# Inverse roots of four kinds of norm as a power on GpSimd, and two norms tile by tile

### What does this kernel compute?

```python
def rmsnorm(x, g):
    x32 = x.astype(F32)
    y = x32 * lax.rsqrt(jnp.mean(x32 * x32, axis=-1, keepdims=True) + EPS)
    return (y * g.astype(F32)).astype(x.dtype)
...
def head_norm_gate(o, g, gate):
    b, h, l, d = o.shape
    o = rmsnorm(o.transpose(0, 2, 1, 3), g).reshape(b, l, h * d)
    return o.astype(gate.dtype) * jax.nn.silu(gate)
...
def hybrid_layer(x_ctx, x_lat, mod_ctx, mod_lat, p, lb_f, lb_b, cos, sin, need_ctx):
    ...
    h_lat = modulate(rmsnorm(x_lat, p['g_pre_mix']), sh_l, sc_l)           # first norm
    y_ctx, y_lat = token_mixer(h_ctx, h_lat, p, lb_f, lb_b, cos, sin, need_ctx)
    x_lat = x_lat + gt_l * rmsnorm(y_lat, p['g_post_mix'])                 # norm behind the output product
    f_lat = ec_moe(modulate(rmsnorm(x_lat, p['g_pre_ffn']), shf_l, scf_l), # norm ahead of the experts
                   p['w_router'], p['w_exp_gate'], p['w_exp_up'], p['w_exp_down'])
    x_lat = x_lat + gtf_l * rmsnorm(f_lat, p['g_post_ffn'])                # last norm
    # the same for the context tokens, in the first layer only
```

### Which lines change?

For the first norm, the head norms, the two norms around the residual sum in the middle of a layer and the last norm, ScalarE now scales inside the square, and GpSimd adds epsilon and raises to the power -0.5. The first and the last norm hand over each tile by itself. In the middle norm each half of a tile is squared when its own half of the output product is done. On GpSimd the head norm's root (`end_pool`) stands behind each mixer's own work and ahead of the next mixer's. The wait for the stores of a layer's end moves behind the next layer's first norm, and in the last layer it stays at the end.

```diff
--- before.py
+++ after.py
@@ -128,6 +128,7 @@
     put("head_ones", np.kron(np.eye(2), np.ones((HD, HD))))
     put("sel", (u % 32 == t[:, 0:EXPERTS]))
     put("eps", np.full((P, 1), EPS))
+    put("half", np.full((P, 1), -0.5))
     f32 = np.ascontiguousarray(np.concatenate(cols, 1))
     return f32, at
 
@@ -772,10 +773,7 @@
                     act.wait_ge(sem("post_done"), NT * (L - 1) + i + 1)
                 else:
                     act.wait_ge(sem("x_loaded"), 16 * NT)
-                ins = nc.scalar.activation(XN(i), XF(i), ACT.Square, accum_out=stat[:, i:i + 1])
-            achain(ins)
-            achain(nc.scalar.activation(stat[:, 8:8 + NT], stat[:, 0:NT], ACT.Ln, bias=eps_col, scale=1.0 / D))
-            nc.scalar.activation(stat[:, 16:16 + NT], stat[:, 8:8 + NT], ACT.Exp, scale=-0.5).then_inc(sem("rstd"), 1)
+                nc.scalar.activation(XN(i), XF(i), ACT.Square, scale=D ** -0.5, accum_out=stat[:, i:i + 1]).then_inc(sem("squared"), 1)
 
         def norm_act(act, L):
             for i in range(NT):
@@ -791,9 +789,31 @@
                                            bias=modv[:, k, s:s + 1], scale=modv[:, 8 + k, s:s + 1])
             ins.then_inc(sem("n1_evac_act"), 1)
 
+        def squared(L):
+
+            return sum(NT + 3 * len(out_tiles(L2)) for L2 in range(L))
+
+        def mid_squared(L, q, second):
+
+            return squared(L) + NT + 2 * q + 1 + second
+
+        def post_squared(L, q):
+
+            return squared(L) + NT + 2 * len(out_tiles(L)) + q + 1
+
+        def rsqrt_pool(out, mean):
+
+            pchain(nc.gpsimd.tensor_tensor(out, mean, eps_col.to_broadcast([P, out.shape[1]]), ALU.add))
+            return nc.gpsimd.tensor_tensor(out, out, tab("half").to_broadcast([P, out.shape[1]]), ALU.pow)
+
+        def norm_rstd_pool(pool, L):
+            for i in range(NT):
+                pool.wait_ge(sem("squared"), squared(L) + i + 1)
+                rsqrt_pool(stat[:, 16 + i:17 + i], stat[:, i:i + 1]).then_inc(sem("rstd"), 1)
+
         def norm_scale_dve(dve, L):
-            dve.wait_ge(sem("rstd"), 3 * L + 1)
             for i in range(NT):
+                dve.wait_ge(sem("rstd"), squared(L) + i + 1)
                 nc.vector.tensor_scalar(XN(i), XF(i), stat[:, 16 + i:17 + i], None, ALU.mult).then_inc(sem("xn_done"), 1)
 
         def norm_dve(dve, L):
@@ -1136,11 +1156,13 @@
             for hf in range(2):
                 a, b = hf * nt // 2, (hf + 1) * nt // 2
                 act.wait_ge(sem("osum"), ended("osum", L, g) + b)
-                nc.scalar.activation(sq[:, a:b], O[:, a:b], ACT.Square).then_inc(sem("sq"), 1)
-            act.wait_ge(sem("ss"), ended("ss", L, g) + 1)
-            achain(nc.scalar.activation(small[:, 96:96 + 4 * nt], small[:, 64:64 + 4 * nt], ACT.Ln, bias=eps_col, scale=1.0 / HD))
-            nc.scalar.activation(small[:, 128:128 + 4 * nt], small[:, 96:96 + 4 * nt], ACT.Exp, scale=-0.5).then_inc(sem("rs"), 1)
+                nc.scalar.activation(sq[:, a:b], O[:, a:b], ACT.Square, scale=HD ** -0.5).then_inc(sem("sq"), 1)
             evac_y_act(act, L, g)
+
+        def end_pool(pool, L, g):
+            nt = len(out_tiles(L))
+            pool.wait_ge(sem("ss"), ended("ss", L, g) + 1)
+            rsqrt_pool(small[:, 128:128 + 4 * nt], small[:, 64:64 + 4 * nt]).then_inc(sem("rs"), 1)
 
         def evac_y_act(act, L, g):
             tiles = out_tiles(L)
@@ -2340,6 +2362,12 @@
                 cols = M[:, i, SLOTW * half:SLOTW * half + SLOTW]
                 nc.gpsimd.tensor_tensor(cols, cols, MP[r % 2], ALU.add).then_inc(sem("merge_sum"), 1)
             for q, i in enumerate(out_tiles(L)):
+                st = stat[:, 8 * (q % 2):8 * (q % 2) + 8]
+                pool.wait_ge(sem("squared"), mid_squared(L, q, 0))
+                pchain(nc.gpsimd.tensor_tensor(st[:, 2:3], st[:, 0:1], st[:, 1:2], ALU.add))
+                rsqrt_pool(st[:, 4:5], st[:, 2:3]).then_inc(sem("rstd"), 1)
+                pool.wait_ge(sem("squared"), mid_squared(L, q, 1))
+                rsqrt_pool(st[:, 7:8], st[:, 5:6]).then_inc(sem("rstd"), 1)
                 pool.wait_ge(sem("xg_done"), mid_before(L) + q + 1)
                 pool.dma_start(xn_ffn[L][tok_tile(q), :], XN(i)).then_inc(sem("mid_stored"), 16)
 
@@ -2364,21 +2392,17 @@
                 ins.then_inc(sem("m_turn_evac"), 1)
             for q, i in enumerate(out_tiles(L)):
                 b = 2 * (q % 2)
-                act.wait_ge(sem("jobs_done"), plan.job_no[L, "out", i, 1])
                 st = stat[:, 0:16].rearrange("p (b c) -> p b c", b=2)[:, q % 2, :]
                 if q >= 2:
                     act.wait_ge(sem("mid_done"), mid_before(L) + q - 1)
-                junk = ME[q % 2]
                 for hb in range(2):
-                    achain(nc.scalar.activation(junk, ps(b + hb), ACT.Square, accum_out=st[:, hb:hb + 1]))
-                achain(nc.scalar.activation(st[:, 2:3], st[:, 0:1], ACT.Identity, bias=st[:, 1:2]))
-                achain(nc.scalar.activation(st[:, 3:4], st[:, 2:3], ACT.Ln, bias=eps_col, scale=1.0 / D))
-                nc.scalar.activation(st[:, 4:5], st[:, 3:4], ACT.Exp, scale=-0.5).then_inc(sem("mid_rstd"), 1)
+                    act.wait_ge(sem("jobs_done"), plan.job_no[L, "out", i, hb])
+                    ins = nc.scalar.activation(ME[hb], ps(b + hb), ACT.Square, scale=D ** -0.5, accum_out=st[:, hb:hb + 1])
+                ins.then_inc(sem("squared"), 1)
 
                 act.wait_ge(sem("mid_done"), mid_before(L) + q + 1)
-                achain(nc.scalar.activation(XN(i), XF(i), ACT.Square, accum_out=st[:, 5:6]))
-                achain(nc.scalar.activation(st[:, 6:7], st[:, 5:6], ACT.Ln, bias=eps_col, scale=1.0 / D))
-                achain(nc.scalar.activation(st[:, 7:8], st[:, 6:7], ACT.Exp, scale=-0.5))
+                nc.scalar.activation(XN(i), XF(i), ACT.Square, scale=D ** -0.5, accum_out=st[:, 5:6]).then_inc(sem("squared"), 1)
+                act.wait_ge(sem("rstd"), mid_squared(L, q, 1))
                 nc.scalar.activation(XN(i), XF(i), ACT.Copy, scale=st[:, 7:8]).then_inc(sem("xg_done"), 1)
 
         def merge_dve(dve, L):
@@ -2390,7 +2414,7 @@
                 nc.vector.tensor_tensor(MP[r % 2], ME[r % 2], ps(2 + r % 2), ALU.mult).then_inc(sem("merge_prod"), 1)
             for q, i in enumerate(out_tiles(L)):
                 s, b = (0 if i < CT else 1), 2 * (q % 2)
-                dve.wait_ge(sem("mid_rstd"), mid_before(L) + q + 1)
+                dve.wait_ge(sem("rstd"), mid_squared(L, q, 0))
                 if q == 0:
                     dve.wait_ge(sem("x_loaded"), 16 * (NT + mid_before(L) + len(out_tiles(L))))
                     dve.wait_ge(sem("row_evac"), before(L, "row_evac") + 8)
@@ -2789,28 +2813,34 @@
             pool.wait_ge(sem("xeT_ready"), EXPERTS * (L + 1))
             for hf, q, i in halves(L):
                 pool.dma_start(XN(i), ffn[L][tok_tile(q), :]).then_inc(sem(f"ffn_loaded{hf}"), 16)
-            for hf, q, i in halves(L):
+            def store(q, i):
                 pool.wait_ge(sem("post_done"), mid_before(L) + q + 1)
                 dst = x_end[tok_tile(i), :] if L < DEPTH - 1 else out[0, tok_tile(i - CT), :]
                 pool.dma_start(dst, XF(i)).then_inc(sem("end_stored"), 16)
-            pool.wait_ge(sem("end_stored"), 16 * (mid_before(L) + len(out_tiles(L))))
+
+            for hf, q, i in halves(L):
+                pool.wait_ge(sem("squared"), post_squared(L, q))
+                rsqrt_pool(stat[:, 16 + q:17 + q], stat[:, q:q + 1]).then_inc(sem("rstd"), 1)
+                if q >= 2:
+                    store(q - 2, i - 2)
+            for hf, q, i in halves(L)[-2:]:
+                store(q, i)
+            if L == DEPTH - 1:
+                pool.wait_ge(sem("end_stored"), 16 * (mid_before(L) + len(out_tiles(L))))
 
         def post_act(act, L):
             nh = len(out_tiles(L)) // 2
-            for hf in range(2):
+            for hf, q, i in halves(L):
                 act.wait_ge(sem(f"ffn_loaded{hf}"), 16 * (mid_before(L) // 2 + nh))
-                c = nh * hf
-                for h2, q, i in halves(L):
-                    if h2 == hf:
-                        ins = nc.scalar.activation(regB[:, 4096 + D * (q - c):4096 + D * (q - c) + D], XN(i), ACT.Square, accum_out=stat[:, q:q + 1])
-                achain(ins)
-                achain(nc.scalar.activation(stat[:, 8 + c:8 + c + nh], stat[:, c:c + nh], ACT.Ln, bias=eps_col, scale=1.0 / D))
-                nc.scalar.activation(stat[:, 16 + c:16 + c + nh], stat[:, 8 + c:8 + c + nh], ACT.Exp, scale=-0.5).then_inc(sem("rstd"), 1)
+                if q >= nh:
+                    act.wait_ge(sem("squared"), post_squared(L, q - nh))
+                nc.scalar.activation(regB[:, 4096 + D * (q % nh):4096 + D * (q % nh) + D], XN(i), ACT.Square, scale=D ** -0.5,
+                                     accum_out=stat[:, q:q + 1]).then_inc(sem("squared"), 1)
 
         def post_dve(dve, L):
             for hf, q, i in halves(L):
```

(8 more changed lines are left out.)

### Where does the old version spend its time?

One profiled execution on the slowest core, in us unless ns is written; L12 is line 12 of the kernel. 1 busy time (PEld: TensorE's weight loads), 2 busy tenths in 40 slices (PEclk: granted clock), 3 DMA queues, 4 the chain that ended last, 5 costly groups with the idle time before them and its releaser, 6 DMA issues.

```text
span 3802.0 us, 41108 instructions
## 1 busy us (share of the span) xinstructions
PE 3179.5 (84%) x17118; PEld 1618.1 (43%) x17118; DVE 834.2 (22%) x1872; ACT 818.1 (22%) x1365; POOL 572.2 (15%) x852
## 2 busy tenths in 40 slices
PE   6998988998977994999997796879984887677774
PEld 3454544564455442343432454545642743222221
DVE  1002232213423014111100203143234312200001
ACT  2013333324212142000001303333340114000001
POOL 0200221001221201121211020130022220111111
PEclk9998888998977996999999898889987798899997
DMA  5231114341321214999998110111123023799996
GB/s 209 89 111 47 37 39 149 133 150 60 63 59 38 88 39 169 375 384 392 389 384 288 56 44 28 56 67 46 56 65 66 10 100 128 283 403 404 405 405 268
DMA packets 241677, 625.60 MB, mean 165 GB/s; under 512 B 48524, under 2 KB 57568, under 8 KB 241408
## 3 DMA queue, kind: packets, MB, share of 16 engines
q1 hardware_dynamic: 203648, 553.72, 38.2%
q0 software_dynamic: 24064, 66.73, 6.3%
q10 hardware_dynamic: 13824, 3.15, 0.5%
HBM read 576.89 MB, written 46.66 MB: 164 GB/s over the span
## 4 chain that ended last, share of the span: by engine, by line
PE 72%; DMA 11%; DVE 6%; ACT 4%; SPq 3%; issue 2%; POOL 1%; ACTq 0%; DVEq 0%; POOLq 0%
PE psum L2580 16%; PE psum L845 12%; DMA ring<-w_exp_down 7%; PE psum L2464 4%; PE psum L2432 4%; PE psum L1626 4%; PE psum L2144 4%; PE psum L1395 3%; PE psum L841 3%; SPq L622 2%; PE psum L1641 1%; PE psum L691 1%; DMA ring<-w_ada 1%; PE psum L1403 1%; PE psum L1659 1%
## 5 line engine op out<-in xcount | busy, mean ns | idle before, releaser
L2580 PE MATMUL psum<-ring,regA 128*32 128x256 f32 (+1 forms) x3072 | 454.1, 502 | 56.2 <-DMA ring<-w_exp_up 32.7
L2580 PE MATMUL psum<-hy,regA 128*32 128x256 f32 (+1 forms) x3072 | 446.3, 497 | 54.0 <-DMA hy<-w_exp_gate 28.2
L845 PE MATMUL psum<-ring,hy 128*128 128x512 f32 (+3 forms) x1312 | 471.5, 520 | 22.9 <-ACT regA L883 19.5
L845 PEld LDWEIGHTS psum<-ring,hy 128*128 128x128 f32 x1312 | 249.7, 194 | 238.7 <-issue 200.3
L2580 PEld LDWEIGHTS psum<-hy,regA 128*32 128x32 f32 (+1 forms) x3072 | 152.5, 125 | 345.5 <-issue 252.3
L2580 PEld LDWEIGHTS psum<-ring,regA 128*32 128x32 f32 (+1 forms) x3072 | 151.9, 126 | 339.8 <-issue 232.7
L2676 DVE TENSOR_TENSOR regA<-regA,psum 128x512 f32<-128x512 f32 (+1 forms) x48 | 27.3, 597 | 601.4 <-PE psum L2580 601.4
L1395 PE MATMUL psum<-ring,hy 128*128 128x512 f32 x320 | 142.1, 598 | 3.5 <-DMA ring<-w_merge 3.5
L1626 PE MATMUL psum<-ring,hy 128*128 128x512 f32 x320 | 145.0, 607 | 0.0
L2144 PE MATMUL psum<-ring,hy 128*128 128x512 f32 x320 | 142.2, 598 | 0.0
L2432 PE MATMUL psum<-ring,hy 128*128 128x512 f32 x320 | 140.6, 592 | 0.0
(11 more groups left out here) (440 smaller groups left out, 4064.3 us busy)
## 6 DMA issues: line engine op xcount, KB each, us to landing
hy<-w_exp_gate SPq DMA_DIRECT2D x60, 2048.0 KB, 13.0
ring<-w_exp_down SPq DMA_DIRECT2D x60, 2048.0 KB, 11.2
ring<-w_exp_up SPq DMA_DIRECT2D x32, 2048.0 KB, 12.2
hy<-w_exp_up SPq DMA_DIRECT2D x32, 2048.0 KB, 16.1
ring<-w_ada SPq DMA_DIRECT2D x24, 2048.0 KB, 7.9
ring<-w_merge SPq DMA_DIRECT2D x16, 2048.0 KB, 7.9
ring<-w_in SPq DMA_DIRECT2D x12, 2048.0 KB, 12.3
ring<-w_out SPq DMA_DIRECT2D x4, 2048.0 KB, 11.2
```

Source lines behind the costliest of these rows:

```text
L845: ins = nc.tensor.matmul(psum[:, n % 2, a:b], hT[:, k, tok_tile(j)], wt[:, k, a:b], start=(k == 0), stop=(k == KB - 1))
L2580: ins = nc.tensor.matmul(psum[cn * g:cn * g + cn, bank + j, 0:width], x[:, 4 * hf + k, c0:c0 + cn], w[:, k, width * g:width * g + width], ...
```

### How fast was the old version?

| what | before |
|---|---|
| median of 3 runs | 3819.78 us (3812.76 to 3821.43) |
| the profiled execution, its time | 3803.76 us |
| the profiled execution, its span | 3802.0 us |
| TensorE matmul busy | 3179.5 us (84%) |
| VectorE, ScalarE, GpSimd busy | 834.2, 818.1, 572.2 us |
| mean granted TensorE clock | 0.904 of 2.4 GHz |
| one table load of ScalarE | 1.28 us |
| TensorE's wait for a layer-0 weight load in attention, L691 | 3.29 us |

### What happened to the run time?

The kernel needs nearly the same time, 0.31% more.

The changed kernel took 3828.45 us (median of 16 runs, 3816.67 to 3836.31) against 3815.39 us for the kernel before on the same chips (median of 16, 3808.03 to 3822.36): ratio 1.0031, 95% interval 1.0021 to 1.0041. It is slower by 0.3%, some 12 us by the ratio and 13 us between the medians. The profiled execution has a span of 3821.4 us against 3802.0 us.

What follows compares the result with a forecast made beforehand. The prediction took TensorE, 84% busy, as the bound, so only its standstills count. Gains of 20.5 us against losses of 22.6 us made about 2 us more: 3821 us, range 3805 to 3835.

Steps and rivals of the forecast that it cites:

- The head norms' power: Head norms other than the second mixer's: nearly no gain, VectorE's multiply hiding the old chain; power assumed about 0.2 us.
- warning of a slow power: Power on GpSimd slow, around 1 us each: the kernel ends at 3835 us; slower was given 0.32 overall.
- The order on GpSimd: Second mixer's end: attention's rotary work waits for the root, 11 us late per layer, partly absorbed in layer 0; cost about 20 us.
- The strongest rival: Attention: later waits for weights absorb the rotary delay, gains remain, 3805 us; faster was given 0.25 overall.
- Behind the last output tile: Each layer's 12.1 us wait: table loads and ScalarE steps leave, five GpSimd operations enter; gain about 5 us per layer, 10 in all.
- Between the layers: The 41.1 us wait: half-by-half and six-tile waits go, but GpSimd starts the first norm after its last store; gain about 7 us.
- The last norm: Norm at the kernel's end: a gain of about 3.5 us.
- The router's table load: Router's Exp finds its table no longer loaded: loss of 1.3 us per layer, 2.6 us in all.

### Why was the prediction nearly right on the time and wrong in several of its terms?

The forecast was 3821 us, some 2 us above the kernel before as then timed (3819.78 us), as a gain of 20.5 us against a loss of 22.6 us. The median came out at 3828.45 us, 13 us above the kernel before in the full comparison: inside the range of 3805 to 3835 us. But the forecast was that nothing would change that counts, and the measured loss of 0.3% is clear of the noise of the runs (ratio 1.0021 to 1.0041). **The main cause is the move of the three head norms' roots to GpSimd. With them back on ScalarE, the rest of the change as it is, the kernel ran at 0.9958 of the kernel before; with their part alone it ran at 1.0071.** By the ratios the head norms' part costs 27 us and the other norms gain 16 us. The cost has two parts. The roots themselves cost about 17 us, of which replacing the power by a multiplication gave back 13 us; what the other 4 us are, or whether they are real, is not shown. The attention rotary work queued behind the second mixer's root costs 11 to 12 us.

**The head norms' power: the term that failed.** The forecast said that apart from the rotary work the head norms would gain nearly nothing, as VectorE's own multiply hid the chain, and it let a power cost what an addition costs. The first half held: GpSimd's addition, started 0.17 us into VectorE's 1.75 us multiply, lasted until that was over (1.67 us). But the power came behind it and took 4.18 us over 24 columns and 2.92 us over 16. TensorE's six waits for the head norm rose from 32.2 to 49.8 us. With the rotary work put ahead of the root, replacing the power by a multiplication of the same shape brought the operation to 0.23 us and the ratio from 1.0003 to 0.9968, 13 us. The forecast had this term at zero. Its warning of a slow power (3835 us) assumed one price per operation, 1 us, and missed that the price goes by column: 0.157 us for each one more.

**The order on GpSimd: right in mechanism, too large.** The forecast was that attention's rotary work, which had run beside the second mixer's end, would begin only behind the root and reach TensorE 11 us late in each layer, of which a 3.3 us wait for a weight load in layer 0 would take up a part: 20 us net. TensorE's new wait was 22.1 us in two layers, as foretold. The wait for the weight load is gone in the changed kernel, and comes back (3.33 us) when the rotary work is put ahead of the root again. The cost was 12 us: the kernel before with nothing but a wait of GpSimd for the root ran at 1.0032. The strongest rival, that later waits would absorb the whole delay (3805 us by the forecast, though its own terms without the 20 us give 3802), did not come about. The missed counter-effect is on VectorE. While GpSimd did rotary work, VectorE's 64-column operations at the mixer's end were slowed: in the kernel before, 16 of them took 7.31 us, and with GpSimd idle 3.60 us. With only that wait for the root added to the kernel before they took 0.28 us each, so it is the order that frees them. The kernel before and the changed one:

```profile
565.26 7.31 DVE L1066 SCALAR_TENSOR_TENSOR cq<-cq,small 128x64 f32<-128x64 f32 x16
```

```profile
571.21 3.60 DVE L1086 SCALAR_TENSOR_TENSOR cq<-cq,small 128x64 f32<-128x64 f32 x16
```

TensorE waits for that chain, so each layer got 4.1 us back (its wait there fell from 12.3 to 8.1 us). The forecast had read the hold-up one way only, GpSimd behind VectorE. The Trainium skill, page "SBUF — State Buffer", section "SBUF: two separate sides", says that the port pair the two engines share is an exclusive lock which whoever starts first holds for the whole instruction; a VectorE operation with two SBUF inputs takes part in it against a GpSimd operation that reads SBUF. By that rule either engine can be the one that waits, and this case's trace agrees: GpSimd's addition lasted 1.67 us beside a VectorE multiply, and VectorE's operation over 64 columns took up to 0.63 us beside GpSimd, 0.28 us without it.

**Behind the last output tile: right.** Four table loads, a half-tile square and three one-column ScalarE steps (the trace of the kernel before has five) were forecast to leave the chain and five small GpSimd operations to enter it: a gain of 5 us per layer. Measured 5.2: the wait fell from 12.1 to 6.9 us in each. A power over one column took 0.55 us there, more than the 0.2 us assumed, but the five operations with their hand-overs still came to 2.1 us (1.2 us ahead of VectorE, 0.9 us ahead of ScalarE's scaling) against 2.2 forecast: the hand-overs were shorter.

```profile
1468.43 0.60 ACT L2400 ACTIVATE regB<-psum 128x512 f32<-128x512 f32 x1 [6.12 <-PE psum L2488]
...
1469.21 0.18 POOL L2367 TENSOR_TENSOR stat<-stat 128x1 f32<-128x1 f32 x1 [6.80 <-ACT regB L2400]
1469.47 0.19 POOL L806 TENSOR_TENSOR stat<-stat,cst 128x1 f32<-128x1 f32 x1
1469.74 0.56 POOL L807 TENSOR_TENSOR stat<-stat,cst 128x1 f32<-128x1 f32 x1
1470.33 1.28 DVE L2423 SCALAR_TENSOR_TENSOR regB<-psum,stat,regB 128x1024 f32<-128x1024 f32 x1 [9.51 <-POOL stat L807]
```

These rows are the changed kernel's: from the output product's end to VectorE 1.9 us, as only the second half's square is left to do, where it was 4.9 us before with the squares of both halves (1449.50 to 1454.39).

**Between the layers: forecast a gain of 7 us, came 1.5.** The last norm of one layer and the first of the next hand over tile by tile there. TensorE's first transpose came sooner, 26.1 us behind the start of the last load of the experts' sums (2093.54 to 2119.63) in place of 31.5 us (2079.20 to 2110.73). Most of it was lost by the first projection, which followed the first transpose after 15.5 us in place of 11.5 us. The changed kernel there:

```profile
2118.82 0.75 DVE L817 TENSOR_SCALAR regA<-cq,stat 128x1024 f32<-128x1024 f32 x1 [1.71 <-POOL stat L807]
2119.02 0.96 POOL L807 TENSOR_TENSOR stat<-stat,cst 128x1 f32<-128x1 f32 x1
2119.63 3.28 PEld L840 LDWEIGHTS psum<-cst,regA 128*128 128x128 f32 x16 [36.13 <-DVE regA L817]
...
2124.79 0.76 DVE L817 TENSOR_SCALAR regA<-cq,stat 128x1024 f32<-128x1024 f32 x1 [0.44 <-POOL stat L807]
2125.45 2.64 DVE L829 TENSOR_SCALAR hy<-psum,modv 128x128 f32<-128x128 f32 x8
...
2126.97 6.35 PE L840 MATMUL psum<-cst,regA 128*128 128x128 f32 x32 [3.66 <-DVE hy L829]
```

GpSimd makes six roots in a row, one per 1.19 us, and VectorE, which does all six scalings ahead of the first copy out of the transposes, is paced by them: they took 6.7 us where they had taken 4.07 us. Handing over tile by tile helps little where the consumer has to finish all tiles before the next step. This is read from the two traces; no run isolated it.

**The last norm: right.** Forecast a gain of 3.5 us at the kernel's end; from the last scatter to the last store's issue 25.9 us became 22.8 us, 3.1 us.

**The router's table load: forecast a loss of 2.6 us, came nothing.** The forecast was that the router's Exp would no longer find its table loaded, 1.3 us in each layer. The load is there (1.28 us) but ran while TensorE transposed, ahead of the operation that ScalarE was waiting for. From ScalarE's copy ahead of it to the Exp it is 3.0 us in both kernels (1471.37 to 1474.36 before, 1486.30 to 1489.30 now).

```profile
1487.13 1.28 ACT L2719 ACT_TABLE_LOAD   x1
1487.17 1.51 PE L2567 MATMUL psum<-cst,regB 128*128 128x16 f32 x12 [0.93 <-ACT regB L2717]
...
1489.30 0.28 ACT L2719 ACTIVATE T<-T 128x96 f32<-128x96 f32 x1 [0.89 <-DVE T L2647]
```

The sum of what was missed: the head norms' roots 17 us too low (13 of them the power, 4 not explained); order 8 us, router 2.6 us too high; between the layers 5.5 us too optimistic. That is about 12 us more loss than forecast, near what was measured (13 against 2). Misses of 22.5 and 10.6 us cancelled in part: that the time landed 7 us from the forecast, inside its range, is in part luck.

### What carries over to other kernels?

Before moving a function to an idle engine, price it there by the columns that it gets: on GpSimd a power is cheap over one column (0.57 us, less than one table load of 1.28 us) and dear over 24 (4.18 us, more than the two table loads, Ln and Exp it replaced, 3.1 us). Look next at what the engine's program order puts behind the new work: an engine that is busy 15% of the time can still hold the next stage up for 11 us when it now waits ahead of work that it used to do early. And count contention both ways, as moving GpSimd's work out of VectorE's way returned 4 us per layer here.

### What did the runs show of the hardware beyond that?

- GpSimd's power grew by 0.157 us per column from 1 to 16 columns and again from 16 to 24 (0.57, 2.92 and 4.18 us), against 0.22 to 0.23 us for a whole multiplication of 16 or 24 columns. Beside back-to-back VectorE work between the layers the one-column power took about 1.5 us and not 0.57 us.
- TensorE's granted clock was low where TensorE had stood still. In the kernel before it was 1.00 from 543 to 553 us, where TensorE was busy throughout, and 0.50, the 1.2 GHz level, from 563 to 573 us, where it ran nothing; over the 50 us from 543 to 593 us, to the second mixer's end, it was 0.72. In the changed kernel it was 0.66 over the 61 us that the same stretch lasted, and 0.50 from 589 to 610 us, around the waits for the root and for the rotary work. In layer 1, behind the 11.5 us wait, it was 0.50 and four score matmuls took 2.92 us; in the changed kernel with the rotary work put ahead of the root, without that wait, it was 1.00 there and they took 1.55 us.

```profile
2582.16 2.92 PE L1663 MATMUL psum<-cq 64*128 64x512 f32 x4 [0.64 <-ACT cq L1607]
```

```profile
2572.10 1.55 PE L1664 MATMUL psum<-cq 64*128 64x512 f32 x4 [0.64 <-ACT cq L1608]
```

- A switch of ScalarE's table cost 1.28 us and no more: in the last norm of the kernel before the load began at 3777.96 us, and Ln, the operation behind it, at 3779.26 us. The Trainium skill, page "ScalarE: Activation LUTs", section "What ACT_TABLE_LOAD costs", gives 1283 ns for the load, which this trace shows, and about 1.4 us of drain on top, which this trace does not show.
